# Banded attention with a sink: values as the stationary operand, two heads in two halves of the array's columns, reciprocals spread by a matmul

**Profile.** One profiled execution on the slowest core, in us unless ns is written; L12 is line 12 of the kernel. 1 busy time (PEld: TensorE's weight loads), 2 busy tenths in 40 slices (PEclk: granted clock), 3 DMA queues, 4 the chain that ended last, 5 costly groups with the idle time before them and its releaser, 6 DMA issues. The chain is left out here.

```text
span 1773.1 us, 25768 instructions
## 1 busy us (share of the span) xinstructions
PE 1735.4 (98%) x9180; PEld 1478.7 (83%) x9180; DVE 1222.1 (69%) x1720; ACT 803.9 (45%) x1577; POOL 767.4 (43%) x494
## 2 busy tenths in 40 slices
PE   8999999999998999999999999899999999999998
PEld 6997888888887999899988878778888888888887
DVE  3628688879948999688833366875666566575767
ACT  3435333435637888656510145633333333344453
POOL 1407577767533898520022232465555555400000
PEclk9999999999999999999999999999999999999999
DMA  8233233435767665412034242233223323385734
GB/s 349 86 109 137 96 119 155 164 133 190 262 181 199 170 146 146 142 33 72 1 143 160 90 166 87 80 109 117 95 98 126 119 95 128 115 281 201 257 105 178
DMA packets 98567, 249.86 MB, mean 141 GB/s; under 512 B 12321, under 2 KB 26017, under 8 KB 98338
## 3 DMA queue, kind: packets, MB, share of 16 engines
q1 hardware_dynamic: 98466, 248.52, 41.9%
HBM read 183.07 MB, written 65.41 MB: 140 GB/s over the span
## 5 line engine op out<-in xcount | busy, mean ns | idle before, releaser
L750 POOL TENSOR_TENSOR ring<-raw_w,ring 128x512 fp32r<-128x512 f32 x120 | 186.8, 1574 | 138.4 <-ACT ring L621 138.3
L78 PE MATMUL psum<-h_hi,ring 128*128 128x512 f32 x400 | 155.8, 390 | 3.0 <-ACT z L667 2.0
L80 PE MATMUL psum<-h_hi,ring 128*128 128x512 f32 x400 | 155.6, 389 | 0.0
L79 PE MATMUL psum<-h_lo,ring 128*128 128x512 f32 x400 | 155.6, 389 | 0.0
L78 PE MATMUL psum<-u_slot 128*128 128x512 f32 x308 | 120.4, 391 | 1.0 <-DVE u_slot L2953 0.8
L80 PE MATMUL psum<-u_slot 128*128 128x512 f32 x308 | 120.2, 390 | 0.0
L79 PE MATMUL psum<-u_slot 128*128 128x512 f32 x308 | 119.9, 389 | 0.0
L621 ACT ACTIVATE ring<-raw_w 128x512 fp32r<-128x512 f32 x120 | 72.5, 626 | 100.5 <-DVE raw_w L915 32.0
L1406 DVE TENSOR_REDUCE mx<-psum 128x1 f32<-128x1280 f32 x64 | 95.1, 1486 | 9.2 <-PE psum L1292 8.8
L1339 ACT ACTIVATE e<-psum,neg_m 128x1280 f32<-128x1280 f32 x64 | 85.0, 1328 | 31.2 <-DVE neg_m L1407 31.2
L2552 POOL TENSOR_TENSOR cut_lo<-i_raw,cut_hi 128x512 fp32r<-128x512 f32 x44 | 66.8, 1519 | 59.3 <-ACT cut_hi L2407 59.3
(11 more groups left out here) (413 smaller groups left out, 5219.9 us busy)
## 6 DMA issues: line engine op xcount, KB each, us to landing
raw_w<-in_w_pairs SPq DMA_DIRECT2D x40, 512.0 KB, 4.5
qk_dram<-room SPq DMA_DIRECT2D x26, 512.0 KB, 3.6
room<-in_w_ada SPq DMA_DIRECT2D x24, 512.0 KB, 5.3
gates_dram<-ost SPq DMA_DIRECT2D x24, 512.0 KB, 3.0
b_g<-gates_dram SPq DMA_DIRECT2D x8, 1536.0 KB, 7.6
stage<-in_w_ff SPq DMA_DIRECT2D x22, 512.0 KB, 5.9
i_raw<-in_w_ff SPq DMA_DIRECT2D x22, 512.0 KB, 4.9
f_dram<-h SPq DMA_DIRECT2D x22, 512.0 KB, 3.3
```

Of the source, the lines that this page charges most:

```text
L78: pe.matmul(out, sh, mh, start=first, stop=False, skip_group_check=onto)
L79: pe.matmul(out, sh, ml, start=False, stop=False, skip_group_check=onto)
L80: return pe.matmul(out, sl, mh, start=False, stop=last, skip_group_check=onto)
L750: pool.tensor_tensor(w_lo[i], source(p, i), w_hi[i].bitcast(F32), ALU.subtract).then_inc(w_lo_ready, 1)
```

**Timings so far.**

| | before |
|---|---|
| time, median of 3 runs | 1775.76 us (1774.87 to 1776.3) |
| span of the profiled execution | 1773.1 us |
| TensorE matmul busy | 1735.4 us (98%) |
| TensorE weight load busy | 1478.7 us (83%) |
| VectorE busy | 1222.1 us (69%) |
| ScalarE busy | 803.9 us (45%) |
| GpSimd busy | 767.4 us (43%) |

**Reference program.**

```python
def sink_softmax(s, sink):
    sk = sink.astype(jnp.float32)[:, :, None, None]
    m = jnp.maximum(jnp.max(s, axis=-1, keepdims=True), sk)
    e = jnp.exp(s - m)
    return e / (jnp.sum(e, axis=-1, keepdims=True) + jnp.exp(sk - m))

# window_sink_attention, for query block i
    kb = lax.dynamic_slice_in_dim(kp, i * WA_BLOCK, band, axis=1)
    vb = lax.dynamic_slice_in_dim(vp, i * WA_BLOCK, band, axis=1)
    s_band = jnp.einsum('bqkgd,bjkd->bkgqj', qblk, kb).astype(jnp.float32) * scale
    s_band = jnp.where(ok, s_band, -jnp.inf)
    s_ctx = jnp.einsum('bqkgd,bjkd->bkgqj', qblk, kc).astype(jnp.float32) * scale
    p = sink_softmax(jnp.concatenate([s_band, s_ctx], axis=-1), sink_g)
    vv = jnp.concatenate([vb, vc], axis=1)
    return jnp.einsum('bkgqj,bjkd->bqkgd', p.astype(v.dtype), vv)
```

**Patch.** The values become the stationary operand (128 keys by 64 columns) and the transposed exponentials move (128 columns). The two heads of a unit write to partitions 0 to 63 and 64 to 127 of the output, one matmul each in turn, so that the output has the head dimension in its rows and needs no transposing back. The reciprocals, one per query, now lie along the columns: a matmul with the reciprocals, broadcast to 64 columns, as the stationary operand and the identity as the moving one spreads them over the rows, ScalarE copies the result from PSUM to SBUF, and VectorE multiplies the output by it. Copies of transposed squares become one instruction a group of four; the third group moves from VectorE to ScalarE. From unit 9 on, the additions for the sinks and the low parts of the output move from VectorE to GpSimd, between its other work. The reciprocals of a unit are taken one step later, and the order of the copies, of the products and of the first products of the merge within a step changes.

```diff
@@ -1512,7 +1513,17 @@
             todo = [(s, k) for s in range(2) for k in range(len(tiles_of(u)))]
             return [todo[n:n + 4] for n in range(0, len(todo), 4)]
 
+        def weights_at(u):
+
+            return pt[u % 2][:].rearrange("p s k n -> p (s k) n")
+
+        def group(u, part):
+
+            return weights_at(u)[:, 4 * part:4 * part + len(squares(u)[part]), :]
+
...
+        POOL_FROM = 9
...
@@ -1521,8 +1532,7 @@
             if 0 <= i - 1 < UN:
                 for part in range(len(squares(i - 1))):
                     ring["turn", i - 1, part] = len(ring)
-            if 0 <= i - 3 < UN:
-                ring["out", i - 3, 0] = len(ring)
+                ring["rec", i - 1, 0] = len(ring)
...
             def turn(u):
-                for s in range(2):
-                    pe.wait_ge(exp_done[s], u + 2)
                 for part, todo in enumerate(squares(u)):
                     b, bank = use("turn", u, part)
+                    for s in sorted({s for s, _ in todo}):
+                        pe.wait_ge(exp_done[s], u + 2)
                     for n, (s, k) in enumerate(todo):
                         mm = pe.transpose(bank[:, n * P:(n + 1) * P], e[u % 2][s][:, k * P:(k + 1) * P], ident[:])
                     mm.then_inc(turned[b], 1)
...
                 b, bank = use("av", u)
-                tiles = tiles_of(u)
+                tiles, out = tiles_of(u), bank[:, 0:P]
+                for n, k in enumerate(tiles):
+                    for s in range(2):
+                        mm = pe.matmul(out[s * HD:(s + 1) * HD, :], val[kv][:, k, :], weights_at(u)[:, s * len(tiles) + n, :],
+                                       start=(n == 0), stop=(n == len(tiles) - 1))
+                mm.then_inc(turned[b], 1)
+
+            def spread(u):
+                pe.wait_ge(rec_ready, u + 1)
+                b, bank = use("rec", u)
                 for s in range(2):
-                    for n, k in enumerate(tiles):
-                        mm = pe.matmul(bank[:, s * HD:(s + 1) * HD], pt[u % 2][:, s, n, :], val[kv][:, k, :], start=(n == 0),
-                                       stop=(n == len(tiles) - 1))
+                    mm = pe.matmul(bank[s * HD:(s + 1) * HD, 0:P], rec[:, u % 4, s:s + 1].to_broadcast([P, HD]), ident[:],
+                                   start=True, stop=True)
                 mm.then_inc(turned[b], 1)
-
-            def out(u):
-                pe.wait_ge(o_ready, u + 1)
-                b, bank = use("out", u)
-                pe.transpose(bank[:, 0:P], o[u % 2][:].rearrange("p s d -> p (s d)"), ident[:]).then_inc(turned[b], 1)
 
...
                 if 2 <= i < UN:
                     scores(i)
                 if i == UN + 1:
+                    first["product"](pe, 0, range(2, BC))
+                if 0 <= i - 2 < UN:
+                    products(i - 2)
+                if i == UN:
                     for s in range(2):
                         pe.wait_ge(exp_done[s], UN + 1)
                     pe.wait_ge(*final("da", GROUPS - 1))
-                    first["product"](pe, 0)
-                if i == UN + 2:
-                    pe.wait_ge(*final("pool", GROUPS - 1))
-                    first["product"](pe, 1, range(2))
-                if 0 <= i - 2 < UN:
-                    products(i - 2)
+                    first["product"](pe, 0, range(2))
                 if 0 <= i - 1 < UN:
                     turn(i - 1)
-                if 0 <= i - 3 < UN:
-                    out(i - 3)
+                    spread(i - 1)
                 if i in POOL_STEPS:
                     pool_product(POOL_STEPS.index(i))
                 for n in range(4):
@@ -1726,10 +1737,11 @@
                         row_sum(n)
                 if i in DA_STEPS:
                     turn_da(DA_STEPS.index(i))
-            first["product"](pe, 1, range(2, BC))
+            pe.wait_ge(*final("pool", GROUPS - 1))
+            first["product"](pe, 1)
             for b in range(2):
                 pe.wait_ge(*last_use(b))
-            pe.wait_ge(*final("out", UN - 1))
+            pe.wait_ge(yc_lo_ready, UN)
...
-            def copy_out(u):
-                b, used = slot("turn", u, 0)
+            def copy_out(u, part):
+                if part >= len(squares(u)):
+                    return
+                b, used = slot("turn", u, part)
                 act.wait_ge(turned[b], used + 1)
-                act.activation(pt[u % 2][:, 0, 0:4, :], banks[4 + b].rearrange("p (k n) -> p k n", n=P), ACT.Copy)\
+                out = group(u, part)
+                act.activation(out, banks[4 + b][:, 0:len(squares(u)[part]) * P].rearrange("p (k n) -> p k n", n=P), ACT.Copy)\
                    .then_inc(free[b], 1)
+
+            def over_copy(u):
+                b, used = slot("rec", u)
+                if u == 0:
+                    act.wait_ge(*att["squares"])
+                if u >= 2:
+                    act.wait_ge(yc_lo_ready, u - 1)
+                act.wait_ge(turned[b], used + 1)
+                act.activation(y_full[u % 2][:], banks[4 + b][:, 0:P], ACT.Copy).then_inc(free[b], 1)
 
             def output_hi(u):
                 kv, blk, pair = at(u)
-                b, used = slot("out", u)
-                act.wait_ge(turned[b], used + 1)
-                act.activation(y_hi[2][:, kv * 2 + pair, blk * P:(blk + 1) * P], banks[4 + b][:, 0:P], ACT.Copy).then_inc(yc_hi_ready, 1)
+                act.wait_ge(*final("av", u))
+                act.activation(y_hi[2][:, kv * 2 + pair, blk * P:(blk + 1) * P], y_full[u % 2][:], ACT.Copy).then_inc(yc_hi_ready, 1)
...
                 if i < UN:
                     exp(i, 0)
                     exp(i, 1)
...
-                if UN - 2 <= i <= UN:
-                    if i == UN - 2:
-                        act.wait_ge(pooled_ready, GROUPS)
-                    first["act"](act, i - UN + 2)
-                if 0 <= i - 1 < UN:
-                    copy_out(i - 1)
                 if i < UN:
                     sinks(i)
-                if 0 <= i - 3 < UN:
-                    output_hi(i - 3)
+                if 0 <= i - 1 < UN:
+                    copy_out(i - 1, 0)
+                    copy_out(i - 1, 2)
+                if 0 <= i - 2 < UN:
+                    output_hi(i - 2)
+                if UN - 3 <= i < UN:
+                    if i == UN - 3:
+                        act.wait_ge(pooled_ready, GROUPS)
...
+        def sinks(eng, u):
+            kv, blk, pair = at(u)
+            head = kv * WA_GROUP + 2 * pair
+            for s in range(2):
+                eng.wait_ge(neg_ready[s], u + 1)
+            eng.tensor_tensor(es[:, u % 2, :], neg_m[:, u % 2, :], sink[:, head:head + 2], ALU.add).then_inc(es_in_ready, 1)
+
+        def output_lo(eng, u):
+            kv, blk, pair = at(u)
+            eng.wait_ge(yc_hi_ready, u + 1)
+            here = (slice(None), kv * 2 + pair, slice(blk * P, (blk + 1) * P))
+            eng.tensor_tensor(y_lo[2][here], y_full[u % 2][:], y_hi[2][here].bitcast(F32), ALU.subtract).then_inc(yc_lo_ready, 1)
 
...
-                first["pool"](pool, n)
+
+            normed(0)
+            normed(1)
+            for u in range(POOL_FROM, UN):
+                sinks(pool, u)
+                if u - 3 >= POOL_FROM:
+                    output_lo(pool, u - 3)
+                g, rest = divmod(u - 4, 3)
+                if rest == 0 and 2 <= g < GROUPS:
+                    normed(g)
+                if u == UN - 2:
+                    first["pool"](pool, 0)
+            output_lo(pool, UN - 3)
+            first["pool"](pool, 1)
+            for u in (UN - 2, LAST):
+                output_lo(pool, u)
+            first["pool"](pool, 2)
 
...
-            def sinks(u):
-                kv, blk, pair = at(u)
-                head = kv * WA_GROUP + 2 * pair
-                for s in range(2):
-                    v.wait_ge(neg_ready[s], u + 1)
-                v.tensor_tensor(es[:, u % 2, :], neg_m[:, u % 2, :], sink[:, head:head + 2], ALU.add).then_inc(es_in_ready, 1)
-
             def reciprocals(ch, u):
                 for s in range(2):
                     v.wait_ge(exp_done[s], u + 2)
                 v.wait_ge(es_ready, u + 1)
                 ch.link(v.tensor_tensor(sums[:, u % 2, :], sums[:, u % 2, :], es[:, u % 2, :], ALU.add))
-                ch.link(v.reciprocal(rec[:, u % 4, :], sums[:, u % 2, :]))
+                v.reciprocal(rec[:, u % 4, :], sums[:, u % 2, :]).then_inc(rec_ready, 1)
+
+            def copy_out(u, part):
+                b, used = slot("turn", u, part)
+                v.wait_ge(turned[b], used + 1)
+                v.tensor_copy(group(u, part), banks[4 + b].rearrange("p (k n) -> p k n", n=P)).then_inc(free[b], 1)
 
             def output(u):
                 b, used = slot("av", u)
-                v.wait_ge(turned[b], used + 1)
                 if u == 0:
                     for done in ("last_out", "squares"):
                         v.wait_ge(*att[done])
```

(75 more changed lines are left out.)

**Estimate beforehand.** ScalarE was to replace TensorE (floor about 143 us) as the limit of the 174.0 us stretch: 98.6 + 19 + 36 = 154, stretch about 158, 16 less. That gave 1760 us, between 1747 and 1776.

**After the run.** About level: a run takes 0.24% more time than it did.

The changed kernel takes 1779.2 us (median of 11 runs, 1777.32 to 1783.73) against 1774.89 us (median of 11) before: a ratio of 1.0024, 95% interval 1.0016 to 1.0032. It is slower by 0.24%, 4.3 us. The profiled executions have spans of 1777.0 us after and 1773.1 us before.

The account below looks back on a forecast made before the run.

Parts of the forecast that it names:

- The overlap of the two halves: Value products on TensorE, 729 to 903 us: if two heads' column halves run side by side, 70 us becomes about 35.
- The strongest way to a slower kernel: Halves do not overlap: products stay at 70 us, the spread adds 11 us, giving 1787 us; slower had chance 0.14.
- TensorE's floor: TensorE's busy time in 729 to 903 us: falls by 31 us to about 143, with spread less transposes adding 4.
- ScalarE takes over as the limit: In 729 to 903 us: 98.6 busy, 19 of added copies and 36 of waiting make 154; stretch about 158 us.
- the 4 us from 154 to 158: Difference between ScalarE's summed 154 us and the about 158 us forecast for the stretch from 729 to 903 us.
- VectorE loses 24 us: VectorE in 729 to 903 us: about 24 us less from three-run copies, and sinks and low halves moved to GpSimd.
- a gain would have reached the end: What stands behind the 729 to 903 us stretch is unchanged and bound by TensorE, so the 16 us gain carries through.

**Why the prediction was wrong.**

The forecast was 1760 us, 16 us faster; measured was 1779.2 us, 4.3 us slower than before and outside the range of 1747 to 1776. The main cause of the slower time is a collision that the prediction did not look for: in their new place VectorE's small additions are held until long GpSimd instructions end, and TensorE waits behind them. With the four GpSimd instructions left out, the changed kernel took 1773.0 us. That even then it was only 0.12% faster lies with TensorE: the prediction put the changes between full-width and half-width weights at nothing.

- **The overlap of the two halves, from 70 to about 35 us of products: right.** Twenty product instructions took 1.07 us on the weight-load engine instead of 2.32, 0.054 us each instead of 0.116. For 608 instructions that is 33 us instead of 70. The strongest way to a slower kernel that the prediction named, no overlap, is not what happened. The Trainium skill, in TensorEngine Tiling (Array Packing), section Key Properties, says that tiles of the array can load weights and multiply in parallel; the trace agrees, with 0.054 us an instruction for two column halves.

- **TensorE's floor falls by 31 us, to 143: the step that failed first.** The sum counted instructions and had no term for going from full-width to half-width weights and back. Four times in each step the weight load stood still for 0.17 to 0.19 us, 0.7 us a step; over 32 steps that is an estimated 22 us of the 31. From start to start in a step without another branch's tile, in the changed kernel against the one before, products went from 2.17 us to 1.24, transposes from 1.13 (with the transpose of the output) to 1.56, the spread added 0.37 and scores went from 1.48 to 1.59: 4.78 us before, 4.76 after. Of these, gaps at the four changes come to about 0.7 us, the spread itself to 0.21 us and a wait for a PSUM bank that VectorE still held to 0.33 us; against them stand 1.1 us saved by the products and 0.1 us for the transpose of the output that goes. With the four colliding GpSimd instructions out of the way, two changes fewer in a step, with ScalarE's copy of the spread reciprocals put earlier so that its PSUM bank comes free in time, took the kernel from 1773.0 to 1766.0 us (without the earlier copy it took 1778.1), and two changes more, with one short transpose between them, took it to 1786.8 us. The Trainium skill, in the same section of TensorEngine Tiling (Array Packing), says that changing the tiling mode drains TensorE; the trace agrees, with 0.17 to 0.19 us without a weight load at each change.

- **ScalarE takes over as the limit, at 154 to 158 us: wrong.** Its added copies were sized well (381 and 274 ns each, where about 410 and 280 were taken), and the durations of its instructions add up to 130.2 us where they had been 110.9, 19 more as forecast. But the instructions overlap in part, and the time in which it was busy grew from 98.6 to 108.3 us only, not to 118; the 4 us from 154 to 158 had no row behind them. Above all it did not set the pace. In 780 to 880 us of the changed kernel TensorE was busy 95 of 100 us and ScalarE 66. Two changes of width more on TensorE alone lengthened the kernel by 13.9 us, which they would not have done if TensorE had had room in most of its steps. TensorE was still the limit, only with gaps in place of work.

- **VectorE loses 24 us: right as a sum, but where its work went was not looked at.** The durations of its instructions add up to 144.1 us before, 123.8 after, and 120.2 without the four GpSimd instructions. The change moves the addition of the row sums and the reciprocal from the end of a step to between the two row maxima. There, in two steps, the addition met GpSimd's 128x1024 additions and multiplications of 2.4 us. It took 1.46 and 1.44 us instead of 0.15, and the sink addition behind it 1.16 and 1.14 us: each ended when GpSimd's instruction did. The second row maximum, the exponential, and VectorE's scaling of the output came late, TensorE waited 2.29 and 2.25 us, and its granted clock then fell to a mean of 0.57 over 4 us and of 0.79 over 8 us. **This is the cause of the slower time**: between the starts of unit 3 and unit 5 the changed kernel lost 6.7 us against the kernel before, and without those four GpSimd instructions it took 1773.0 us, 0.12% faster than before, while taking them from the kernel before changed nothing (ratio 0.9996). Nearly half of the loss is the clock: in a run with extra matmuls behind the waits it stayed at 1.00, and the same matmuls that had taken 8.0 us at the lower clock took 4.8. The Trainium skill, in SBUF — State Buffer, section Who interferes with whom, says that a VectorE instruction with two SBUF inputs contends with a GpSimd instruction that reads SBUF, and the section SBUF: two separate sides says that the one that starts first has the shared ports for the whole instruction while the other blocks; the trace agrees, to within 0.03 us at the four ends.

So the outcome is two sums: about 6 us lost once, at a collision of two engines (1779.2 against 1773.0 us), and about 2 us won in all the rest (0.12%), where a gain of 16 us was forecast and the changes of the weights' width ate most of it. In the profiled executions the changed kernel is 3.9 us longer: the products of the first unit begin 1.4 us later, the way from there to the products of the last unit is 3.6 us longer (168.6 instead of 165.1), and what stands behind is 1.0 us shorter, so that a gain would have reached the end, as the prediction had it. The first products began between 732.3 and 736.8 us in the runs of the changed kernel and its variants, and why was not tried.

**What to carry to other kernels.**

When a matmul is cut into column halves to run in pairs, count how often TensorE goes from full to half width in a step, and put all half-width work in one run: here the grouping of products and spread was worth 7 us together with an earlier copy out of the PSUM bank that it moved, and cost 5 us without that copy. When a short VectorE instruction with two SBUF operands is moved, see which long GpSimd instructions run at its new place: it can last until they end, however small it is, and it costs where work that TensorE waits for stands behind it. A share of 98% busy for TensorE says that its rows follow each other, not that fewer or shorter instructions will make the step shorter by their sum.

**What the runs showed of the hardware that was not expected.**

- A change between 128x128 and 128x64 weights cost 0.17 to 0.19 us without a weight load each time, in both directions; with only two instructions between changes it came to about 0.26 us each, start to start.
- A VectorE addition of two columns per partition lasted 1.46 us beside a GpSimd instruction of 2.39 us; the row maximum with its operand in PSUM kept its 0.80 us beside the next one.
- A wait of 2.29 us on TensorE, in a stretch where it was busy 1.71 of 4 us, was followed by a mean clock of 0.57 over the next 4 us; with about 2.3 us of extra matmuls right behind a wait of 2.18 us the clock stayed at 1.00.
